# Attention values formed in the block stage, and attention's step ahead of the mLSTM's step

**Trace summary.** One profiled execution on the slowest core, in us unless ns is written; L12 is line 12 of the kernel. 1 busy time (PEld: TensorE's weight loads), 2 busy tenths in 40 slices (PEclk: granted clock), 3 DMA queues, 4 the chain that ended last, 5 costly groups with the idle time before them and its releaser, 6 DMA issues.

```text
span 1390.1 us, 17296 instructions
## 1 busy us (share of the span) xinstructions
PE 1370.0 (99%) x6549; PEld 1149.7 (83%) x6549; DVE 817.6 (59%) x1404; ACT 544.3 (39%) x960; POOL 420.8 (30%) x258
## 2 busy tenths in 40 slices
PE   8999999999999999999999999999999999999998
PEld 7878888888888878888888888888888887888886
DVE  7886767473744343448555784447834457433586
ACT  7663353344444334343423534335343445111122
POOL 0186545454544331012211221102210122222551
PEclk9999999999999999999999999999999999999999
DMA  9512333322233323314434244122342157354543
GB/s 332 190 63 87 113 121 121 122 91 105 107 122 122 124 91 93 75 31 122 126 95 129 74 134 129 52 56 62 121 109 60 31 160 280 106 181 152 179 136 106
DMA packets 62124, 163.73 MB, mean 118 GB/s; under 512 B 21745, under 2 KB 21873, under 8 KB 59990
## 3 DMA queue, kind: packets, MB, share of 16 engines
q1 hardware_dynamic: 57754, 149.86, 33.3%
q10 hardware_dynamic: 3168, 8.70, 1.8%
q0 software_dynamic: 1120, 4.06, 1.0%
HBM read 124.10 MB, written 38.50 MB: 117 GB/s over the span
## 4 chain that ended last, share of the span: by engine, by line
PE 55%; DVE 4%; DMA 3%; ACT 1%; POOL 1%; issue 1%; SPq 1%; ACTq 0%; DVEq 0%
PE banks L581 14%; PE banks L583 14%; PE banks L582 14%; PE banks L1344 2%; PE banks L1334 2%; DMA wraw<-in_w_all 2%; PE banks L1294 2%; PE banks L1300 2%; PE banks L1353 1%; PE banks L1292 1%; DVE xc L1678 1%; PE banks L1283 1%; POOL wlo L1194 1%; DVE cv L1595 1%; DMA part<-in_w_ada_gate 1%; PE banks L1322 1%
## 5 line engine op out<-in xcount | busy, mean ns | idle before, releaser
L581 PE MATMUL banks<-h_hi,whi 128*128 128x512 f32 x704 | 283.3, 402 | 0.0
L1194 POOL TENSOR_TENSOR wlo<-wraw,whi 128x1024 fp32r<-128x1024 f32 x44 | 109.0, 2477 | 550.5 <-ACT whi L1424 524.5
L583 PE MATMUL banks<-h_hi,wlo 128*128 128x512 f32 x704 | 275.3, 391 | 0.0
L582 PE MATMUL banks<-h_lo,whi 128*128 128x512 f32 x704 | 274.2, 389 | 0.0
L583 PEld LDWEIGHTS banks<-h_hi,wlo 128*128 128x128 f32 x704 | 132.2, 188 | 28.7
L582 PEld LDWEIGHTS banks<-h_lo,whi 128*128 128x128 f32 x704 | 132.7, 188 | 25.4
L581 PEld LDWEIGHTS banks<-h_hi,whi 128*128 128x128 f32 x704 | 132.5, 188 | 25.0
L687 POOL TENSOR_TENSOR wlo<-w_sum,whi 128x512 fp32r<-128x512 f32 x80 | 118.6, 1484 | 102.9 <-ACT whi L812 102.9
L581 PE MATMUL banks<-t_hi,whi 128*128 128x512 f32 x320 | 125.6, 392 | 3.2 <-POOL wlo L687 3.2
L582 PE MATMUL banks<-t_lo,whi 128*128 128x512 f32 x320 | 125.5, 392 | 0.0
L583 PE MATMUL banks<-t_hi,wlo 128*128 128x512 f32 x320 | 125.5, 392 | 0.0
(11 more groups left out here) (372 smaller groups left out, 2742.2 us busy)
## 6 DMA issues: line engine op xcount, KB each, us to landing
wraw<-in_w_all SPq DMA_DIRECT2D x80, 512.0 KB, 4.0
queries_keys<-fin SPq DMA_DIRECT2D x12, 1024.0 KB, 4.0
raw<-in_w_all SPq DMA_DIRECT2D x20, 512.0 KB, 4.4
qa<-queries_keys SPq DMA_DIRECT2D x12, 768.0 KB, 9.0
s_wada<-in_w_ada_cols SPq DMA_DIRECT2D x16, 512.0 KB, 6.2
sig_c<-merge_gates SPq DMA_DIRECT2D x6, 1024.0 KB, 7.4
merge_gates<-fin SPq DMA_DIRECT2D x5, 1024.0 KB, 3.9
raw_lo<-in_x SPq DMA_DIRECT2D x8, 512.0 KB, 8.9
```

The source lines that it names most:

```text
L581: t_.matmul(out, w_hi, x_hi, start=first, stop=False)
L582: t_.matmul(out, w_hi, x_lo, start=False, stop=False)
L583: return t_.matmul(out, w_lo, x_hi, start=False, stop=last)
L1194: nc.gpsimd.tensor_tensor(to, wraw[:, q % 2, :], hi.bitcast(F32), ALU.subtract).then_inc(w_split, 1)
```

**Timings so far.**

| what | value |
|---|---|
| median of 3 runs | 1399.95 us (1397.35 to 1400.77) |
| profiled execution, its own time | 1391.94 us |
| its span in the profile | 1390.1 us |
| granted TensorE clock | 0.997 |
| TensorE matmul busy | 1370.0 us (99%) |
| TensorE weight load busy | 1149.7 us (83%) |
| VectorE busy | 817.6 us (59%) |
| ScalarE busy | 544.3 us (39%) |
| GpSimd busy | 420.8 us (30%) |

**Task.**

```python
h = rms_norm(x, g_norm) * (1 + scale) + shift          # scale, shift, gate from silu(c) @ w_ada
xa, va, oa, za, ia, fa, qa, ka, vat, zb, ga, gb = split(h @ w_in)
xc = silu(causal_conv(xa))
q_m, k_m = per head: xc_h @ w_q, xc_h @ w_k
h_m = mlstm_chunkwise(q_m, k_m, va, ia, fa)            # chunks of 128 tokens, carried state
h_m = rms_norm(sigmoid(oa) * h_m, g_head) + skip * xc
y_m = (h_m * silu(za)) @ w_out_mlstm
qh, kh, vh = rotary(qa), rotary(ka), vat
o_g, lse_g = dilated_window_attention(group g of qh, kh, vh)
o_a = sum_g softmax_g(lse_g) * o_g
y_a = (o_a * silu(zb)) @ w_out_attn
x = x + gate * ((sigmoid(ga) * y_m + sigmoid(gb) * y_a) @ w_out)
out = rms_norm(x, g_final)
```

**Modification.** The twelve attention value projections leave the heads and are formed in the block stage as six more pairs, stored in a DRAM tensor and loaded in each head. A head's chunks go from ten to seven, and its three remaining ones are cut into eight parts each instead of four, so that there are again 24 points. At a point the attention's step now stands ahead of the mLSTM's step on TensorE and VectorE, and ahead of `inter` on ScalarE; the mLSTM starts at point 4 (was 3), the attention at 4 (was 5). The products of `w_ada`'s gate part move from head 1 into the last block pairs, in whole rows. Ring slots of the split weights are renumbered, since seven is odd.

```diff
-VO, VG, ZA, ZB = 0, 4, 7, 9
-MAIN = 10
+VO, ZA, ZB = 0, 4, 6
+MAIN = 7
...
-XA0 = QK0 + HEADS * GROUPS
+V0 = QK0 + HEADS * GROUPS
+XA0 = V0 + HEADS * GROUPS // 2
...
+def ring_slot(i, n):
+    return (i * MAIN + n) % 2
...
+        v_d = dram("attn_values", [GROUPS, HEADS, P, S])
...
+        if V0 <= r < XA0:
+            e = (r - V0) % 2
+            return v_d[group(r), 2 * e:2 * e + 2].rearrange("b p s -> p b s")
...
+            if V0 <= r < V0 + KT:
+                load_gate(r - V0)
+        sp.wait_ge(acc_used, KT)
+        sp.dma_start(acc_d, acc[:]).then_inc(acc_out, 16)
         store(PAIRS - 1)
...
+            elif V0 < r <= V0 + KT:
+                gate_part(r - V0 - 1)
...
-    POINTS = 4 * (MAIN - VG)
-    SCORES, ATTEND, NORM, TURN = 3, 5, 20, 23
+    PARTS_OF = 4
+    POINTS = 2 * PARTS_OF * (MAIN - ZA)
+    SCORES, ATTEND, NORM, TURN = 4, 4, 20, 23
+
+    def point(n, h, part):
+        return 2 * PARTS_OF * (n - ZA) + PARTS_OF * h + part
...
+        eng.wait_ge(acc_out, 16)
...
+        def load_values(i, g):
+            if g < 2 and i:
+                sp.wait_ge(um_done, 2 * i)
+            elif g == 2:
+                sp.wait_ge(v_turned, 6 * i + 2)
+            sp.dma_start(tn[g % 2], v_d[g, i]).then_inc(v_in[g % 2], 16)
...
+                if p == 1:
+                    for g in range(2):
+                        load_values(i, g)
                 if p == 4:
                     for g in range(2):
                         load_queries_keys(i, g)
+                if p == 5:
+                    load_values(i, 2)
+                    load_queries_keys(i, 2)
+                    save_stats(i, 0)
+                    if i + 1 < HEADS:
+                        load_conv_inputs(i + 1)
+                if p == 6:
+                    save_stats(i, 1)
+                    save_stats(i, 2)
...
-                for k in range(KH * half, KH * half + KH):
+                each = KT // PARTS_OF
+                for k in range(each * part, each * part + each):
...
             def turn_values(g):
-                for h in range(2):
-                    pe.wait_ge(kept[h], i * MAIN + VG + g + 2)
+                pe.wait_ge(v_in[g % 2], 16 * (i + 1) if g == 1 else 16 * (2 * i + 1 + g // 2))
+                pe.wait_ge(qk_kept, i * 4 + 4)
...
             def mixing(u):
                 m, at = mlstm_step(u), attend_step(u)
+                if at:
+                    attend(*at)
                 if m is not None and m % 2:
                     numerator((m - 1) // 2)
...
-                if at:
-                    attend(*at)
-
-            for n in range(VO, VG):
+            for n in range(VO, ZA):
                 for s in range(2):
                     project_tokens(n, s)
             fold_weights()
-            for n in range(VG, MAIN):
+            for n in range(ZA, MAIN):
                 for h in range(2):
-                    for half in range(2):
-                        project(n, h, half)
-                        if (n, h, half) == (VG, 0, 1):
+                    for part in range(PARTS_OF):
+                        project(n, h, part)
+                        if (n, h, part) == (ZA, 0, 1):
                             head_q()
...
-                        mixing(4 * (n - VG) + 2 * h + half)
+                        mixing(point(n, h, part))
...
             def mixing(u):        # ScalarE
                 m, at = mlstm_step(u), attend_step(u)
-                if m is not None and m % 2:
-                    inter((m - 1) // 2)
                 if at:
                     attend(*at)
                 if m is not None and m % 2:
+                    inter((m - 1) // 2)
                     square((m - 1) // 2)
...
-                        if (n, h, half) == (VG, 1, 0):
+                        if (n, h, part) == (ZA, 0, 2):
                             if i == 0:
                                 head_decays()
                             intra_weights()
...
             def mixing(u):        # VectorE
                 m, at = mlstm_step(u), attend_step(u)
+                if at:
+                    attend(*at)
                 if m is not None and m % 2:
                     head_out((m - 1) // 2)
...
-                if at:
-                    attend(*at)
                 if u == NORM:
                     head_norm()
                 if u == NORM + 1:
                     head_normed()
-                if i == 1 and VG <= u < VG + 2 * KT:
-                    gate_part(u - VG)
```

More of the change, by code:

```diff
@@ L65, in product_done @@
 def product_done(i, n, h):
-    return 2 * i * CHUNKS + 2 * n + h + (3 if n >= VG else 1)
+    return 2 * i * CHUNKS + 2 * n + h + (3 if n >= ZA else 1)
 def fold_done(i):
-    return 2 * i * CHUNKS + 2 * VG + 2
+    return 2 * i * CHUNKS + 2 * ZA + 2
+def ring_slot(i, n):
+    return (i * MAIN + n) % 2
 def at_product(r, j):
@@ L197, in build @@
         rows_out, early_out = sem("rows_out"), sem("early_out")
+        acc_in, acc_used = sem("acc_in"), sem("acc_used")
         def first_weights(sp, q):
@@ L271 @@
     ("hin", [P, DH + 1], F32), ("hnb", [P, DH + 1], F32), ("small", [P, 4], F32), ("vr", [P, 6, NCH], F32),
-    ("sm", [P, 2, 2, 2 * P], F32), ("pT", [P, 2, 2, P], F32), ("nm", [P, 2, 2], F32), ("acc", [P, D], F32), ("part", [P, HALF], F32),
+    ("sm", [P, 2, 2, 2 * P], F32), ("pT", [P, 2, 2, P], F32), ("nm", [P, 2, 2], F32),
     ("cv", [P, S], F32), ("sg", [P, S], F32), ("xc", [P, 2, S], F32), ("tn2", [P, 2, S], F32),
@@ L594, in blocks @@
     (t1_hi, t1_lo, t1_raw), (t2_hi, t2_lo, t2_raw), (t3_hi, t3_lo, t3_raw), (t4_hi, t4_lo, t4_raw) = T["sums"].values()
-    rows_d, r1_d, wi_d, sig_d, qk_d, xa_d = (T[n] for n in ("rows_d", "r1_d", "wi_d", "sig_d", "qk_d", "xa_d"))
+    rows_d, r1_d, wi_d, sig_d, qk_d, xa_d, v_d, acc_d = \
+        (T[n] for n in ("rows_d", "r1_d", "wi_d", "sig_d", "qk_d", "xa_d", "v_d", "acc_d"))
+    acc_in, acc_used, acc_out = (T[n] for n in ("acc_in", "acc_used", "acc_out"))
+    cc, acc = T["lasting"]["cc"], cosT
     w_in, pair_in, fin_out, w_split, w_high = (T[n] for n in ("w_in", "pair_in", "fin_out", "w_split", "w_high"))
@@ L616, in blocks @@
     PLAIN_BANKS, XA_BANKS = (2, 0), (0, 6)
-    is_qk = lambda r: QK0 <= r < XA0
-    group = lambda r: (r - QK0) // 4 if is_qk(r) else 0
+    is_qk = lambda r: QK0 <= r < V0
+    group = lambda r: (r - QK0) // 4 if is_qk(r) else (r - V0) // 2 if V0 <= r < XA0 else 0
     turns = lambda r: is_qk(r) and (r - QK0) % 4 < 2
@@ L660, in load_positions, with load_gate @@
             sp.dma_start(sinT[:].bitcast(I32), a["positions"].partition_broadcast(P)).then_inc(rows_out, 16)
+        def load_gate(k):
+            if k:
+                sp.wait_ge(acc_used, k)
+            else:
+                sp.wait_ge(roped, 1 + rotated(V0))
+            sp.dma_start(rot[:], a["w_ada_gate"][k * P:(k + 1) * P, :]).then_inc(acc_in, 16)
         for r in range(PAIRS):
@@ L686, in low @@
             pool.wait_ge(s_high, o + 1)
-            nc.gpsimd.tensor_tensor(wlo4[:, o % 4, :], source(r, j), whi4[:, o % 4, :].bitcast(F32), subtract).then_inc(s_split, 1)
+            nc.gpsimd.tensor_tensor(wlo4[:, (o + 2) % 4, :], source(r, j), whi4[:, (o + 2) % 4, :].bitcast(F32), subtract).then_inc(s_split, 1)
         pool.wait_ge(x2_split, 1)
@@ L691, in gpsimd @@
         pool.wait_ge(w_high, 1)
-        nc.gpsimd.tensor_tensor(wlo[:, 1, :], wraw[:, 1, :], whi[:, 1, :].bitcast(F32), subtract).then_inc(w_split, 1)
+        nc.gpsimd.tensor_tensor(wlo[:, 0, :], wraw[:, 1, :], whi[:, 0, :].bitcast(F32), subtract).then_inc(w_split, 1)
         for r in range(PAIRS):
@@ L713, in plain @@
                 pe.wait_ge(early_kept, h + 1)
-            w_hi, w_lo = (x2_hi[:], x2_lo[:]) if j == 0 else (whi[:, 1, :], wlo[:, 1, :])
+            w_hi, w_lo = (x2_hi[:], x2_lo[:]) if j == 0 else (whi[:, 0, :], wlo[:, 0, :])
             tok = slice(h * HALF, (h + 1) * HALF)
@@ L745, in product @@
                 cols = slice(k * P, (k + 1) * P)
-                mm = three_pass(t_, bank(r, j), whi4[:, o % 4, cols], wlo4[:, o % 4, cols], hi[:, k, :], lo[:, k, :],
+                mm = three_pass(t_, bank(r, j), whi4[:, (o + 2) % 4, cols], wlo4[:, (o + 2) % 4, cols], hi[:, k, :], lo[:, k, :],
                                 k == 0, k == KH - 1)
@@ L811, in weight_high @@
                 act.wait_ge(s_added, made(r, j))
-            A(whi4[:, o % 4, :], source(r, j), ACT.Copy).then_inc(s_high, 1)
+            A(whi4[:, (o + 2) % 4, :], source(r, j), ACT.Copy).then_inc(s_high, 1)
         def keep_first(r):
@@ L843, in scalar @@
         act.wait_ge(w_in[1], 32)
-        A(whi[:, 1, :], wraw[:, 1, :], ACT.Copy).then_inc(w_high, 1)
+        A(whi[:, 0, :], wraw[:, 1, :], ACT.Copy).then_inc(w_high, 1)
         for j in range(2):
@@ L993, in weight_sums, with gate_part @@
             combine(3, quarter(r, 0, 1), sum_at[6], ALU.subtract)
+        def gate_part(k):
+            dve.wait_ge(acc_in, 16 * (k + 1))
+            if k:
```

(79 more changed lines are left out.)

6 lines of the change are left out of this document (1 added, 5 removed).

**Effect.** The edit hardly moved the run time (+0.42%).

The changed kernel takes 1399.95 us (median of 12 runs, 1395.89 to 1406.18); the kernel before, on the same chip, 1397.12 us (12 runs, 1389.31 to 1400.77). The ratio is 1.0042, with a 95% interval of 1.0023 to 1.0060: slower by 5.9 us, where 1407 us was forecast, 0.5% above the 1400 us it set out from, in a range of 1393 to 1420. The two medians lie only 2.8 us apart; the twelve runs of the kernel before include the three on record before the change was timed (1397.35 to 1400.77), and the median of the other nine is 1395.08 us, 4.9 us under the changed kernel. The profiled execution took 1396.29 us, against 1391.94 us before.

A forecast was written before the change was run, and what follows sets the result against it. TensorE, busy for 99% of the span, was taken to bound the kernel. Terms: 1400 - 16.4 (saving) + 12 (loads) + 10 (norm) + 2 (round trips, folded weights) = 1407.6 us, stated as 1407, range 1393 to 1420.

The forecast's parts named there:

- The saving: TensorE: 576 value-projection matmuls leave the heads, 504 join a block stage that stays full; 72 fewer at 0.23 us, 16.4 us removed.
- The norm's chain: Output turning at point 23: about 9.3 us from last numerator through norm, less cover; 2.6 us waiting per head, 10 us.
- The load of queries and keys: Each head's start: loads land about 9.0 us after issue, about 5 us covered; TensorE waits about 3 us per head, 12 us.
- The order inside a point: Heads' points: attention first keeps about one point of distance around mLSTM round trips; 2 us added, including earlier folded-weights use.
- The strongest way to the other side: Heads: loads land in 5 us, norm chain fits but for 1 us per head; 1390 us. Faster by over 0.3%: chance 0.18.

**Why the prediction came out right, and where its terms were off.**

The main cause: the change saves 72 matmuls of 0.23 us, 16.4 us, and gives more than that back in the heads. Each head has 24 points, places at which one step of the mLSTM and one of the attention are put between projection matmuls, and a point now holds 6 such matmuls instead of 12, so there is less work to wait behind. TensorE's waits in the heads rise from 3.8 to 19.8 us, of which 10.2 us are for the norm before the output is turned (transposed) and 6.8 us for the load of queries and keys, and stretches at half clock (1.2 instead of 2.4 GHz) behind them cost another 5.0 us. Together with 2.1 us of small losses and 1.7 us less lost to half clock near the block stage's start that is +5.0 us, and the span of the profiled execution grew by 4.4 us; the ratio of 1.0042 (1.0023 to 1.0060) is about 5.9 us. The direction and its mechanism, less work but more waiting in the heads, were forecast; that the total came so near is in part luck, as one term was 5 us too high and one of 5 us was missing.

- **The saving** was put at 72 x 0.23 = 16.4 us and a full block stage. Right: the part ahead of the heads grew by 112.1 us (504 matmuls at 0.227 us are 114.4), without a new wait, and the heads' work fell by what 576 matmuls take, but for 2.1 us.
- **The norm's chain** before the head's output is turned was put at 2.6 us of waiting in each head, 10 us in all. Measured: 10.2 us, 2.5 to 2.6 us in each. What was missed is that ScalarE stood just behind it. With the norm's multiply left out, that wait went, but one of 1.6 to 1.8 us per head came for a bank that ScalarE empties only after a table load and two sigmoids, and the kernel was 6 us faster (1.0000 against 1.0042) instead of 10 or more. With the mLSTM and the norm a point earlier and all work done, the wait went too, and 1.6 us per head came for a copy that stood behind the norm's table loads.
- **The load of queries and keys** was put at 3 us of waiting in each head, 12 us in all. The mechanism was right, the size was not: 6.8 us. By the prediction's own figures, 9.0 us less 5 of cover, the wait would be 4 us a head and the total 1411 us; it took 3. And 9.0 us, the profile's median over all the issues of that row, is not what the first scores wait for: from the first group's first issue to its first scores were 6.4 to 7.3 us, and the cover was the forecast 5 us. Sharing was not the main reason: loaded without the second group beside it, it still cost 5.6 us.
- **The order inside a point**, attention first, was said to keep the mLSTM's round trips covered, with 2 us for them and for the folded weights. The round trips did show no wait, but the order is not the reason. With the mLSTM's step put back ahead of the attention's the kernel took 1398.88 us, ratio 1.0031 (1.0009 to 1.0053), no different from 1.0042, and there was no wait at the round trips either; its waits came to 19.9 us, against 19.8 us. Of the 2 us, the profile shows 1.2 us, as a wait for the folded weights.
- **The clock** had no term in the sum. Three waits of 2.4 to 2.6 us were followed by half clock, 1.7 us each, in the profiled execution; over all its executions the mean granted clock is 0.9925. For the kernel before it is 0.9961 and 0.9966 in its 31 and 23 executions beside the experiments, and of 1395 us the difference is 5 to 6 us. Its medians there were 1394.32 and 1390.67 us, though, against 1397.12 us beside the changed kernel, where its clock is on record for the profiled execution alone (0.997); so the clock's share of the 5.9 us is an estimate. By chance it made up for the load that was sized too high.

The strongest way to the other side named 1390 us, by a faster load and a norm chain that fits. An edit of that kind, all work done (mLSTM and norm a point earlier, the second group's load held back), took 1389.57 us, ratio 0.9989 (0.9974 to 1.0004): level with the kernel before, which took 1390.67 us beside it, as 14.6 us of waits stay and only the clock's 5.0 us in the heads are gone whole. The 1390 us was meant against 1400, a ratio of 0.993, and nothing here reached that; that the two figures agree is chance.

Open: the kernel with the mLSTM and norm a point earlier is 10.2 us shorter in its heads in one profile, but only about 4 us faster by its ratio (1.0014 against 1.0042). Between the profiles of the seven changed kernels the block stage varied from 497.9 to 504.8 us, by a wait of 2 to 6 us for GpSimd's weight split and by half clock near 103 us; these are single executions, and how much of the difference between heads and medians this explains was not tried.

**What to carry to other kernels.**

Work that TensorE does between an engine's steps is also their cover: price a saving by the matmuls taken out and, point by point, by the distance that is left between a step and what needs it, on every engine whose queue the step stands in. After naming the longest chain look for the next one behind it; in these heads, whether the norm's multiply was left out or moved a point earlier, the named wait of 10.2 us went and 6.3 to 6.8 us of it came back behind ScalarE. A wait of over 2 us on TensorE should carry a price for the clock behind it, here 1.7 us in six cases of ten; one of 1.5 to 1.9 us had it once in 27.

**What the runs showed of the hardware.**

In the heads, clock drops go with the length of the single wait more than with the sum. With 19.8 us of waits of up to 2.6 us the changed kernel's heads had three drops; with the mLSTM's step first and 19.9 us of waits, none above 1.8 us, they had none, and the mean clock over all executions was 0.9960. Over the eight profiles, six of the ten waits above 2 us in the heads were followed by half clock, and one of the 27 waits of 1.5 to 1.9 us. So 1.8 us is no safe bound. That one wait is in the kernel without the norm's multiply, timeline and view of stretches:

```profile
990.46 0.52 PE L589 MATMUL banks<-whi,h_hi 128*128 128x512 f32 x1 [1.70 <-issue]
...
992.00:994.00 2.00, 2.00 (x6) 1.56 (x5) 2.00 (x2) 1.09 (x2) 2.00 (x1) 0.50 0.00 0
```

Equal waits do not fare alike: in the changed kernel that of 2.54 us before 713.16 was followed by half clock, the one of 2.54 us before 850.81 was not. The Trainium skill, page "TensorE: Matmul & The Clock Gate", Part 1, says that the throttled clock is the default and activity lifts it, and that the look at activity runs free of the kernel; these rows agree, as the levels are 0.50 and 1.00 and the outcome varies for one length.

ScalarE loads a table before the norm's logarithm (844.60) and another before its exponential (846.12), 1.28 us each, in every head. The Trainium skill, page "ScalarE: Activation LUTs", section "Table sets: the hidden batching unit", has logarithm and then exponential at one load, as one set holds both; in this kernel's trace the build made two. Whether one would shorten the chain was not tried.
